# Order of the first loads and products in a hybrid attention layer on eight cores

### Which function is being tuned?

```python
h = rmsnorm(x, mix_norm_g[i])                  # x: (4, 4096, 1024)
z = h @ w_in[i]                                # 1024 x 4096
q, k, v, g_attn, cb, cc, ch, g_conv = jnp.split(z, split_at, axis=-1)
...
o_attn = diff_attention(q[:, :, 0], q[:, :, 1], k[:, :, 0], k[:, :, 1], vh, lam)
...
x = x + jnp.concatenate([o_attn, o_conv], axis=-1) @ w_out[i]
gate = jax.nn.sigmoid(rmsnorm(x, ple_norm_g[i]) @ w_ple_gate[i])
x = x + gate * (p[i] @ w_ple_proj[i])
return rmsnorm(x, final_norm_g)
```

### What does the change do?

The row buffers for the first tiles become eight instead of four (the four new ones lie in the SGA tensor, which attention uses only later). The gain GMIX is loaded through the sync queue behind row tile 0 instead of through ScalarE's. The value weights are asked for by GpSimd once row tile 0 has landed, with the constants made before that. Row tiles 1 to 7 are asked for at once. The plan computes the values of tiles 0 to 7 before the first keys; the key products of both first groups of four tiles follow, the query weights are asked for after the first of them, then come values 8 to 11 and only then the queries.

```diff
-NXT = 4
+NXT = 8
...
-        if k + 6 < 20:
-            p.add("load_x", k + 6)
+        if k + 8 < 20:
+            p.add("load_x", k + 8)
...
     p.add("load_x", 0)
     p.add("load_gmix", 0)
-    p.add("load_x", 1)
     p.add("load_w", "v")
+    for k in range(1, 8):
+        p.add("load_x", k)
     for k in range(2):
         squared(k)
         p.add("xn", k)
-    for k in range(2, 6):
-        p.add("load_x", k)
+    for k in range(2, 4):
+        squared(k)
     for k in range(2):
         turned(k)
-    for k in range(2):
+        p.add("xn", k + 2)
+        squared(k + 4)
+    p.add("load_w", "k")
+    for k in range(8):
         values(k)
-    for k in range(2, 4):
-        squared(k)
-        p.add("xn", k)
-    p.add("load_w", "k")
-    for k in range(4, 6):
-        squared(k)
-    for k in range(2, 4):
-        turned(k)
-        values(k)
-    for kind in ("load_consts", "sel", "iotas"):
-        p.add(kind, 0)
-    for h in range(NH):
-        projected("k", h, 0)
-    turned(4)
-    for k in range(4, 8):
-        if k < 7:
-            turned(k + 1)
-        values(k)
-        if k == 5:
-            p.add("load_w", "q")
-    for h in range(NH):
-        projected("k", h, 1)
+        turned(k + 2)
+        if k == 3:
+            for kind in ("load_consts", "sel", "iotas"):
+                p.add(kind, 0)
     for j in range(2):
         for h in range(NH):
-            projected("q", h, j)
-            if h % 2:
-                turned(8 + 2 * j + h // 2)
+            projected("k", h, j)
+            if h == 2:
+                turned(10 + j)
+        if j == 0:
+            p.add("load_w", "q")
...
     for k in range(8, 12):
         values(k)
-        if k % 2:
-            turned(12 + k // 2 - 4)
+    for j in range(2):
+        for h in range(NH):
+            projected("q", h, j)
+            if h == 2:
+                turned(12 + j)
...
+        self.XT += [SGAF[:, q * 2064:q * 2064 + 2048].bitcast(F32) for q in range(4)]
...
+def row_slot(k):
+
+    return k % 8 if k < 16 else k % 4
+
+
+def row_load(k):
+    return sum(row_slot(e) == row_slot(k) for e in range(k + 1))
...
+            elif key == "v":
+                pool.wait_ge(*ld.rows(0))
             load_w(key)
...
-            if k >= NXT:
-                sp.wait_ge(*done("xn", k - NXT))
-            sp.dma_start(out=m.XT[k % NXT], in_=m.x_d[k * 128:(k + 1) * 128, :]).then_inc(ld.x[k % NXT], 16)
+            if row_load(k) > 1:
+                sp.wait_ge(*done("xn", max(e for e in range(k) if row_slot(e) == row_slot(k))))
+            sp.dma_start(out=m.XT[row_slot(k)], in_=m.x_d[k * 128:(k + 1) * 128, :]).then_inc(ld.x[row_slot(k)], 16)
+
+        elif kind == "load_gmix":
+            sp.dma_start(out=m.GMIX, in_=m.gmix_d).then_inc(ld.gmix, 16)
```

More of the change, by code:

```diff
@@ L745, in rows @@
     def rows(self, k):
-        return self.x[k % NXT], 16 * (k // NXT + 1)
+        return self.x[row_slot(k)], 16 * row_load(k)
     def turned(self, k):
@@ L987, in vector_program @@
                 dve.wait_ge(*done("x_p", k - 2))
-            dve.scalar_tensor_tensor(out=m.XN[k % 2], in0=m.XT[k % NXT], scalar=m.rstd_all[:, k:k + 1], in1=m.GMIX, op0=ALU.mult,
+            dve.scalar_tensor_tensor(out=m.XN[k % 2], in0=m.XT[row_slot(k)], scalar=m.rstd_all[:, k:k + 1], in1=m.GMIX, op0=ALU.mult,
                                      op1=ALU.mult).then_inc(sem["xn"], 1)
@@ L1265, in scalar_program @@
     for kind, key in p.steps:
-        if kind == "load_gmix":
-            act.dma_start(out=m.GMIX, in_=m.gmix_d).then_inc(ld.gmix, 16)
-        elif kind == "sq":
+        if kind == "sq":
             k = key
@@ L1273, in scalar_program @@
                 act.wait_ge(*done("sq", k - 1))
-            act.activation(out=m.JUNK, in_=m.XT[k % NXT], func=AF.Square, scale=1.0 / 32.0,
+            act.activation(out=m.JUNK, in_=m.XT[row_slot(k)], func=AF.Square, scale=1.0 / 32.0,
                            accum_out=m.ss_all[:, k:k + 1]).then_inc(sem["sq"], 1)
@@ L1352, in load_w @@
                        in_=m.win_d[WBLOCK[block]]).then_inc(ld.w[WBUF[block]], 16)
+    pool.memset(m.ident_f[:], 0.0).then_inc(sem["ident_0"], 1)
+    pool.wait_ge(*done("ident_0", 0))
+    pool.affine_select(out=m.ident_f[:], in_=m.ident_f[:], pattern=[[1, 128]], base=0, channel_multiplier=-1,
+                       compare_op=ALU.not_equal, fill=1.0)
+    pool.memset(m.ones_b[:], 1.0)
+    pool.memset(m.ones_f[:], 1.0)
+    pool.memset(m.mhalf[:], -0.5)
+    pool.memset(m.sel[:], 0.0)
+    pool.memset(m.VA[:, :, :, 128:129], 1.0).then_inc(sem["pool_consts"], 1)
     for kind, key in p.steps:
```

### What did one profiled run look like?

How to read it: one execution, slowest core, us unless ns; L and a number is a source line. 1 busy time by engine, 2 the same in 40 slices (tenths; PEclk the granted TensorE clock), 3 DMA queues, 4 the chain that set the end, 5 groups by cost and what they waited for, 6 DMA issues and landing times.

```text
span 908.2 us, 17765 instructions; the slowest of 8 cores (901.4 to 908.2 us)
## 1 busy us (share of the span) xinstructions
PE 783.0 (86%) x6150; PEld 415.4 (46%) x6150; DVE 436.4 (48%) x650; ACT 521.0 (57%) x612; POOL 267.1 (29%) x354
## 2 busy tenths in 40 slices
PE   2789989999998979999989898998899789988563
PEld 1334434565554545555444454444554455444221
DVE  2537432334225656446567564356324723454267
ACT  3325428776665657666444467755875597655231
POOL 2436633241102123210353453032403231240420
PEclk9989999999999999999999999999999999999877
DMA  8553345331430002220000265313111310222012
GB/s 212 143 139 93 82 105 131 94 80 24 75 67 1 1 1 48 94 48 1 2 1 1 48 89 121 71 59 105 48 24 59 105 48 13 71 67 86 0 36 104
DMA packets 46836, 58.94 MB, mean 65 GB/s; under 512 B 35488, under 2 KB 35616, under 8 KB 45472
## 3 DMA queue, kind: packets, MB, share of 16 engines
q1 hardware_dynamic: 43728, 43.14, 16.8%
q0 software_dynamic: 2880, 14.16, 9.3%
q10 hardware_dynamic: 144, 0.52, 0.2%
HBM read 55.19 MB, written 8.39 MB: 70 GB/s over the span
## 4 chain that ended last, share of the span: by engine, by line
PE 68%; DVE 13%; issue 7%; ACT 5%; DMA 4%; POOL 2%; DVEq 0%; SPq 0%; ACTq 0%; POOLq 0%
PE psR L775 26%; PE psA L903 15%; PE psS L879 7%; PE psS L775 6%; PE psR L780 6%; ACT ZONE L1325 4%; PE psS L877 3%; DMA ZONE<-x 2%; DVE HT L1240 2%; DMA ZONE<-w_in 1%; DVE ZONE L1123 1%; PE psR L966 1%; DVE SGA L1151 1%; DVE ZONE L1200 1%; PE psR L911 1%
## 5 line engine op out<-in xcount | busy, mean ns | idle before, releaser
L1325 ACT ACTIVATE ZONE<-psS,bias 128x1024 bf16<-128x1024 f32 (+3 forms) x284 | 284.5, 1058 | 119.0 <-PE psS L881 118.6
L903 PEld LDWEIGHTS psA<-VA,ZONE 128*128 128x128 bf16 x3034 | 188.0, 98 | 44.3 <-issue 8.6
L903 PE MATMUL psA<-VA,ZONE 128*128 128x129 bf16 x3034 | 207.7, 221 | 0.1
L775 PE MATMUL psR<-HT,WB 128*128 128x512 bf16 x536 | 131.0, 388 | 14.4 <-DVE ZONE L1090 10.0
L879 PE MATMUL psS<-QT,KT 64*128 64x512 bf16 (+3 forms) x396 | 125.7, 374 | 10.8 <-ACT ZONE L1325 9.8
L881 PE MATMUL psS<-QT,KT 64*128 64x512 bf16 (+3 forms) x396 | 126.2, 375 | 0.0
L775 PEld LDWEIGHTS psR<-HT,WB 128*128 128x128 bf16 x536 | 48.0, 99 | 86.9 <-issue 40.4
L1325 ACT ACTIVATE ZONE<-psS,negM 128x1024 bf16<-128x1024 f32 x48 | 50.8, 1110 | 31.1 <-PE psS L881 31.1
L775 PE MATMUL psR<-HT 128*128 128x512 bf16 x208 | 49.1, 379 | 13.5 <-DVE HT L1240 13.5
L879 PEld LDWEIGHTS psS<-QT,KT 64*128 64x128 bf16 x396 | 26.8, 93 | 73.2 <-issue 60.4
L1325 ACT ACTIVATE ZONE<-psS,bias_own 128x1024 bf16<-128x1024 f32 x48 | 50.9, 1111 | 13.3 <-PE psS L881 13.1
(11 more groups left out here) (174 smaller groups left out, 1115.8 us busy)
## 6 DMA issues: line engine op xcount, KB each, us to landing
ZONE<-x SPq DMA_DIRECT2D x32, 512.0 KB, 4.8
y<-HT SPq DMA_DIRECT2D x16, 512.0 KB, 2.6
WB<-w_in POOLq DMA_DIRECT2D x6, 1024.0 KB, 9.6
KT<-x SPq DMA_DIRECT2D x8, 512.0 KB, 3.5
VA<-x SPq DMA_DIRECT2D x8, 512.0 KB, 3.5
HT<-w_g POOLq DMA_DIRECT2D x1, 2048.0 KB, 15.9
ZONE<-w_in POOLq DMA_DIRECT2D x1, 1024.0 KB, 12.6
MIXC<-w_in POOLq DMA_DIRECT2D x1, 1024.0 KB, 15.6
```

Source lines behind the costliest of these rows:

```text
L775: ins = pe.matmul(bank, lhsT=lhs(c), rhs=rhs(c), start=(c == 0), stop=(c == 7))
L903: ins = pe.matmul(m.psA[bk][:, col * 129:col * 129 + 129], lhsT=m.ET[e][:, j * 512 + sb * 128:j * 512 + (sb + 1) * 128], rhs=m.VA[:, t["h" ...
L1325: act.activation(out=dst.rearrange("p (j q) -> p j q", j=2)[:, :, s0:s1], in_=scores, func=AF.Exp, bias=bias, scale=1.0).then_inc(sem["exp ...
```

### How fast was the old version?

| | before |
|---|---|
| time, median of 3 | 909.06 us (908.62 to 911.63) |
| profiled execution | 909.24 us, span of its slowest core 908.2 us |
| spans of the cores | 901.4 to 908.2 us |
| TensorE busy over the span | 783.0 us (86%), mean granted clock 0.968 |
| TensorE busy, 0 to 10 us | 0.00 us |
| TensorE busy, 10 to 15 / 15 to 20 us | 1.01 / 1.81 us |
| TensorE busy, 20 to 30 / 30 to 40 us | 6.67 / 9.06 us |
| TensorE busy, 60 to 70 us | 7.20 us, granted clock 0.66 |
| TensorE busy, 70 to 110 us | 40.00 of 40 us |
| one product (eight matmuls 128x512) in the chain, clock 1.00 | 1.73 us |
| one transposed tile (eight 128x128) in the chain | 0.45 to 0.55 us |
| one norm (four matmuls with 32 columns of ones) | 0.33 us |

### Did it help?

Faster: a run takes 1.3% less time than it did.

| | before | after |
|---|---|---|
| time, median | 909.06 us | 898.18 us |
| ratio after to before, 95% interval | | 0.987 (0.9847 to 0.9893) |
| span of the slowest core | 908.2 us (core 5) | 897.1 us (core 7) |
| spans of the cores | 901.4 to 908.2 us | 892.6 to 897.1 us |
| first value product, slowest core | 19.20 us | 21.05 us |

The account below looks back on a forecast made before the run. The prediction took TensorE as mostly the engine everything waits for, also in attention. Of 15 us lost, 7 stay and 1 is lost at the start: 15 - 7 - 1 = 7 us less, so 902 us, range 897 to 908 us.

Parts of the forecast that it names:

- the gain lies ahead of attention and is carried to the end: Whole kernel: change acts on the first 65 us or so; attention, bound by TensorE, moves the end by nearly the same.
- The first value product: Start of the kernel: first value product estimated at 19 to 21 us, no gain, perhaps a loss of 1 us.
- The first row tile: Start of the kernel: row tile 0 shares queues with less, so its norm and transpose come some 3 us sooner.
- The losses behind the first product: First value product to queries: 12 us lost by TensorE, plus 3.1 us at low clock behind; together 15 us.
- the wait for the query weights, and the low clock behind it: Before the queries: 3.6 us wait and 3.1 us clock loss nearly vanish, as weights are needed some 15 us after request.
- the 7 us that were kept of the 15: Behind the first product: 7 us of loss remain, from VectorE's pace, small waits for rows and a spell at low clock.
- About 4 us of them were to come from VectorE: Eight values: VectorE paces them at 2.66 us a tile against 2.2 us of TensorE, losing about 4 us.

### Why the prediction had the direction right and the gain too small

The time fell because TensorE no longer stops between the first value product and the first score product: from one to the other the slowest core needs 101.08 us instead of 114.06. Of these 13.0 us, 9.3 are idle time that is gone and 3.7 are shorter busy time, mostly time at low clock. The main cause is the new order of the products. With the old order put back under the new loads and buffers, the kernel took 911.17 us instead of 898.18. Within the new order it is needed that each tile is transposed two tiles ahead of its value product (the lead of two tiles): with every value product put right behind its own tile's transpose, the kernel took 908.08 us, with seven waits of 0.9 to 1.5 us for the copy into HT. The eight row buffers keep that lead supplied: with four of them the new kernel took 904.09 us, as TensorE then waited up to 5.5 us for one row tile whose load took 12.50 us beside the key weights. The third part is the request for the query weights: moved ahead of the first keys in the kernel before, it alone gave 904.4 us. These parts do not add up, since each takes away waits that also hide behind the others: the new order and loads with four buffers gave about 5 us, the new loads and eight buffers with the old order nothing. The move of the gain GMIX to the sync queue was part of each of these runs but the one on the kernel before, and its own share is not shown.

Point by point:

- That the gain lies ahead of attention and is carried to the end: right. Attention starts 11.13 us sooner and the span ends 11.1 us sooner.
- The first value product was to start at 19 to 21 us, perhaps with a loss of 1 us. It started at 21.05 us, a loss of 1.85 us, as the value weights, asked for only once row tile 0 had landed, took 14.41 us beside seven row tiles. The first row tile was to be ready some 3 us sooner; VectorE normalised it at 9.58 instead of 10.49 us, 0.9 us sooner, and it was the second tile that gained most (11.71 instead of 16.76 us). With the value weights asked for at once, and all else of the new kernel kept, they landed some 3 us sooner (first product at 17.5 to 18.7 us instead of 20 to 22), and the second row tile was squared at 10.0 to 13.9 us on the eight cores instead of 9.1 to 10.5. That run took 897.9 us, the same as the new kernel. The Trainium skill, DMA: Bandwidth & Descriptors, section Queues, rings and completion order, says that each DMA engine takes turns between the queues that have work for it, packet by packet. The two runs agree with it in that rows and weights, on different queues, delay each other.
- The losses behind the first product were put at 15 us: 12 us up to the queries and 3.1 us at low clock behind them. The first of these was counted with eight transposed tiles; the timeline of the kernel before has six between the first value product and the first query product, so the work is 30.7 us and the loss 12.9 us. With the 3.1 us that makes 16.0 us.
- That the wait for the query weights, and the low clock behind it, would vanish: right. TensorE's clock from 60 to 70 us went from 0.66 to 1.00, with no wait on them.
- The step that was mis-sized is the 7 us that were kept of the 15. About 4 us of them were to come from VectorE, which would pace the eight values at 2.66 us a tile, the sum of its three durations. The products in fact started 2.17 us apart, TensorE's own pace, and the kernel lost 2.9 us there, all of it at the low clock of the start: about the 3 us that were left in the 7 for small waits and low clock, and none of the 4. Two things were overlooked. VectorE's instructions overlap a little, so its pace was less than the sum of the durations; and it had four tiles normalised and two copied when TensorE started.

VectorE's timeline in the new kernel, core 7, shows its pace (start us, length us, engine, line, operation, operands):

```profile
30.50 0.69 DVE L1005 CAST VA<-psS 128x512 bf16<-128x512 f32 x1
31.09 0.68 DVE L995 COPY HT<-psA 128x1024 bf16<-128x1024 bf16 x1
31.69 1.28 DVE L989 SCALAR_TENSOR_TENSOR ZONE<-SGA,rstd_all,ZONE 128x1024 bf16<-128x1024 f32 x1
32.89 0.69 DVE L1005 CAST VA<-psS 128x512 bf16<-128x512 f32 x1
33.49 0.68 DVE L995 COPY HT<-psA 128x1024 bf16<-128x1024 bf16 x1
```

From one copy into HT to the next it is 2.40 us (31.09 to 33.49), for 0.69 + 0.68 + 1.28 = 2.65 us of durations. It falls behind TensorE by 0.2 us a tile, less than 2 us in eight tiles, and the stock of two tiles outlasts that. In the run with the value weights asked for at once the stock was smaller, two tiles normalised on core 2, and there the products did start 2.4 us apart, at VectorE's pace. So the forecast that VectorE would be the limit names a limit that was near, but not reached.

The predicted gain was 7 us and the measured one 10.9 us (909.06 - 898.18); the 4 us between them are this one term. The two smaller errors, 1 us too little loss in the kernel before and 0.85 us too little loss at the start, cancelled each other, which is luck, and 898.18 us lies only 1.2 us inside the stated range of 897 to 908 us.

### What carries over to other kernels?

When one engine prepares tiles for another in program order, look first at how far ahead of its use each tile is prepared: taking away a lead of two tiles cost the new kernel 10 us, while eight buffers with the old order of products brought nothing. When two engines have nearly the same pace, a stock of a few tiles at the start decides which of them sets it, so take start times from a timeline rather than add durations. And look at a load that comes late by its request: in the kernel before, one moved line alone gave 5 us.

### What did the runs show of the hardware?

- The same wait can be followed by very different times on different cores of one execution. With the old order on the new loads, cores 4 and 6 had the same wait of 2.28 us; behind it core 4 ran at full clock (1.89 us for eight matmuls as the timeline gives them) and core 6 at half (3.57 us) until about 40 us, and core 6 started its first keys 4.5 us later. So an average wait says little of the slowest core's time.
- With each value product right behind its own tile's transpose, seven waits of 0.9 to 1.5 us left the granted clock at 1.00 on every core, while single longer ones were followed by half clock: 3.63 us on the query weights in the kernel before, 5.5 us with four buffers.
- The length of a wait alone does not say which it will be. Ahead of the last value products TensorE waits once for GpSimd (MIXC, for a norm). In the kernel before and in the new one alike this wait was longest on the slowest core, 1.91 and 1.85 us, and there alone the next two products took 2.97 and 2.55 us (new kernel: 2.98 and 2.54) where the other seven cores, with 0.4 to 1.7 us, had 1.9 us each. A wait of 2.04 us at the same place, in the run without the lead of two tiles, was followed by 1.90 and 1.89 us. The two products took 5.15 us on the slowest core of the new kernel (115.02 to 120.17 us) and 3.46 us on core 0 (113.29 to 116.75 us). So 1.7 us of the slowest core's time lie here, beside the wait itself, in both kernels alike, and no run set out to change it.
- Matmuls of 512 columns followed each other every 216 ns at full clock (1.73 us for eight) and every 427 ns behind the start of the new kernel (on core 7 the second and the third start at 21.43 and 21.86 us). The Trainium skill, TensorE: Matmul & The Clock Gate, section Part 1: The HAM clock gate (the "warmup" mystery), gives 215.7 and 426.7 ns for them at 2.4 and 1.2 GHz; both agree.
- A row tile of 512 KB landed in 4.74 us as the first transfer of all and in 12.50 us beside 1 MB of converted weights; the weights took 12.63 us and 14.41 us.
